# Order of the weight loads in a mixture-of-experts loop: down before gate and up

### What is the reference?

```python
# routed_experts: every token goes to 8 of 64 experts (D = 1024, EXPERT_DIM = 256)
def expert_block(acc, inp):
    tok, w, e = inp
    rows = h_pad[tok]
    y = swiglu(rows, w_gate[e], w_up[e], w_down[e])   # (silu(rows @ gate) * (rows @ up)) @ down
    return acc.at[tok].add(y * w[:, None]), None
```

### What was edited?

In the loop, the wait for the down buffer and the issue of the down load now stand ahead of the wait for the gate and up buffers and their two loads. The pairs of loads, their tiles, buffers and waits are the same.

```diff
             with sp.Fori(0, NTILES // 2 - 1) as pair:
                 i = 2 * pair
                 for b in range(2):
+                    load_down(i + (b + 2), b, i + (b + 1))
                     load_gate_up(i + (b + 4), b, 2 * i + (2 * b + 6))
-                    load_down(i + (b + 2), b, i + (b + 1))
             load_down(NTILES - 1, 0, NTILES - 2)
```

### What did one profiled run look like?

The page is one execution under the profiler, slowest core; times in us unless marked ns, Lnnn a source line. Parts: engine busy times, 40 slices in busy tenths (PEclk is TensorE's granted clock), DMA queues, the critical chain, the costliest instruction groups (busy, mean ns, idle before and its releaser), DMA issues.

```text
span 2759.7 us, 33228 instructions
## 1 busy us (share of the span) xinstructions
PE 2590.5 (94%) x9614; PEld 1657.7 (60%) x9614; DVE 1696.4 (61%) x1994; ACT 1218.4 (44%) x1613; POOL 765.3 (28%) x848
## 2 busy tenths in 40 slices
PE   4999999989999999999948999999999999999997
PEld 3445545533333666645416777777677777777775
DVE  6022234477776111133636888887888888888887
ACT  3012123256665111011005666665565666666664
POOL 0000000033442000011273443343443443434443
PEclk9999998889999999999878999999999999999999
DMA  7010010021112111131126887889879756765666
GB/s 276 8 31 15 16 31 23 0 92 61 61 50 65 46 46 46 67 128 46 56 100 229 254 258 212 235 261 319 272 221 294 212 139 187 194 160 132 160 157 155
DMA packets 135661, 366.92 MB, mean 133 GB/s; under 512 B 21104, under 2 KB 68208, under 8 KB 112816
## 3 DMA queue, kind: packets, MB, share of 16 engines
q1 hardware_dynamic: 96736, 265.63, 26.5%
q0 software_dynamic: 38864, 100.52, 18.2%
HBM read 539.94 MB, written 75.69 MB: 223 GB/s over the span
## 4 chain that ended last, share of the span: by engine, by line
PE 68%; DVE 9%; DMA 8%; issue 6%; POOL 3%; ACT 3%; SPq 2%; DVEq 0%; ACTq 0%; POOLq 0%
PE ps L573 65%; DMA region<-in_w_e_down 7%; DVE gate_up_parts L1476 3%; POOL slot_table L1616 3%; PE ps L763 2%; ACT gate_up_parts L1013 1%; SPq L529 1%; DVE tmp L1107 1%; DVE rows_low L1470 1%; DVE down_parts L1458 0%; PE ps L781 0%; SPq L524 0%; DMA region<-in_w_ada 0%; SPq L525 0%; ACT region L839 0%
## 5 line engine op out<-in xcount | busy, mean ns | idle before, releaser
L573 PE MATMUL ps<-region 128*128 128x512 f32 (+8 forms) x2988 | 1211.4, 545 | 16.4 <-DVE region L1304 7.0
L573 PEld LDWEIGHTS ps<-region 128*128 128x128 f32 (+2 forms) x2988 | 516.1, 192 | 534.2 <-issue 446.5
L573 PE MATMUL ps<-gate_up_parts,rows_high 128*128 128x512 f32 x2032 | 648.6, 401 | 18.9 <-DVE rows_low L1470 18.8
L1476 DVE TENSOR_TENSOR gate_up_parts<-gate_up,gate_up_parts 128x2048 fp32r<-128x2048 f32 x256 | 574.8, 2288 | 10.7 <-ACT gate_up_parts L1013 10.7
L1013 ACT CAST gate_up_parts<-gate_up 128x2048 fp32r<-128x2048 f32 x256 | 477.5, 1922 | 39.2 <-DMA out_rows<-region 38.9
L573 PEld LDWEIGHTS ps<-gate_up_parts,rows_high 128*128 128x128 f32 x2032 | 379.4, 192 | 97.0 <-issue 19.0
L573 PE MATMUL ps<-gate_up_parts,rows_low 128*128 128x512 f32 x1016 | 401.9, 396 | 0.0
L1650 POOL DMA_INDIRECT out_rows<-region,tmp x127 | 254.9, 2007 | 393.7 <-DVE region L1465 242.2
L839 ACT ACTIVATE region<-ps 128x256 f32<-128x256 f32 (+4 forms) x275 | 123.1, 449 | 518.8 <-PE ps L573 509.6
L1465 DVE SCALAR_TENSOR_TENSOR region<-ps,tmp,region 128x1024 f32<-128x1024 f32 x127 | 162.9, 1283 | 112.9 <-PE ps L573 112.8
L573 PE MATMUL ps<-down_parts,act_high 128*128 128x512 f32 x508 | 221.3, 517 | 4.1 <-issue 3.0
(11 more groups left out here) (220 smaller groups left out, 2386.0 us busy)
## 6 DMA issues: line engine op xcount, KB each, us to landing
gate_up<-in_w_e_gate SPq DMA_DIRECT2D x128, 1024.0 KB
gate_up<-in_w_e_up SPq DMA_DIRECT2D x128, 1024.0 KB
region<-in_w_e_down SPq DMA_DIRECT2D x127, 1024.0 KB
region<-in_w_ada SPq DMA_DIRECT2D x12, 2048.0 KB, 8.9
region<-in_w_in SPq DMA_DIRECT2D x36, 512.0 KB, 4.2
region<-in_x SPq DMA_DIRECT2D x16, 512.0 KB, 14.9
out_rows<-region SPq DMA_DIRECT2D x9, 512.0 KB, 2.6
region<-in_w_in SPq DMA_DIRECT2D x2, 2048.0 KB, 22.4
```

Source lines behind the costliest of these rows:

```text
L573: return pe.matmul(o, l, r, start=start, stop=stop, skip_group_check=skip)
L1476: dve.tensor_tensor(gu_lo[b][:, :, ks, :], e_gu[b][:, :, ks, :], gu_hi[b][:, :, ks, :].bitcast(F32), ALU.subtract).then_inc(w_lo, 1)
```

### How fast was the old version?

| | us |
|---|---|
| median of 3 runs | 2746.13 |
| lowest, highest | 2742.10, 2753.51 |
| profiled execution, its own time | 2761.41 |
| profiled execution, span | 2759.7 |
| TensorE busy in the span | 2590.5 |
| DMA bytes in the span | 366.92 MB |

### What happened to the run time?

Slower: a run takes 1.9% more time than it did.

| | before | after |
|---|---|---|
| median, us | 2751.24 (6 runs, 2742.10 to 2754.17) | 2801.10 (6 runs, 2799.36 to 2812.24) |
| span of the profiled execution, us | 2759.7 | 2799.2 |
| granted TensorE clock, of full speed | 0.962 | 0.958 |

The ratio is 1.0193, with a 95% interval of 1.0171 to 1.0215: about 50 us slower. The bytes moved are the same, 366.92 MB.

A forecast was written before the change was run, and what follows sets the result against it. The prediction took TensorE as the limit in the expert loop, with about 20 us at most to gain from better-timed loads. It added 5 us for backed-up places: 2746 + 5 = 2751 us, range 2732 to 2772.

The forecast's parts named there:

- The wait for down weights disappears, and the lateness moves to gate and up: ScalarE's 88.1 us wait in 29 places goes, since 1 MB no longer queues behind 2 MB; gate and up become late.
- Gate leaves 4.4 us later, about 12.3 us into the step, down where it was: Sync engine's issues: down kept in place by its product wait, gate and up after it, near 1817.3 instead of 1812.95.
- The issue work between down and gate: Sync engine: gate and up leave about 1.5 us after down because of its issue work.
- The window for the three megabytes shrinks from 10.5 to 9.4 us: Time from first issue to the last moment 3 MB must have landed for the casts: 1.1 us less.
- Where the queue is backed up, its rate decides; ten places at 0.5 us each: Weight loads: order changes nothing in a backed-up queue; perhaps ten starts of new-expert runs add 0.5 us each, +5 us.
- At most 20 us can come from better-timed loads: Expert loop: TensorE's two large waits, 11.2 + 9.4 = 20.6 us between 1760 and 2760 us, cap any gain.
- ScalarE takes late gate and up weights better, and the 20 us come back: Strongest opposing case: the activations' move stands ahead of these weights, so most of 20.6 us returns, about 2728 us.

### Why the prediction missed the size

The forecast was 2751 us, in practice no change, with a chance of 25% for slower. Measured were 2801 us, 50 us more.

**Main cause.** In the sync engine's program, gate and up now stand behind the wait for the down product, a buffer that they don't use. They leave 12.3 to 12.6 us after the start of a step (a step takes 9.69 us) instead of 7.85 us, and land too late for their cast two steps on. With the same order but no down weights moved in the loop the kernel took 2758.9 us, against 2710.4 us for the old order without them: 48.5 us, the size of the whole loss, with no down bytes in play. With the old order of the loads and only the wait moved ahead, it took 2846.3 against 2745.4 us; there the down weights, issued last, were late (ScalarE waited 221.0 us for them, before 119.5).

Step by step, what the prediction said:

- *The wait for down weights disappears, and the lateness moves to gate and up.* Right. ScalarE's wait for down fell from 119.5 us in 37 places to 2.8 us in 8, and its wait for up weights rose from 0.3 to 114.9 us in 48, over the loop from 1500 us on.
- *Gate leaves 4.4 us later, about 12.3 us into the step, down where it was.* Right: gate left at 12.3 us with gate and up alone and at 12.6 us with all three matrices, 4.4 and 4.7 us later than before; down left 0.4 us earlier. The issue work between down and gate was put at 1.5 us and took 2.35 us; that the gate issue came out right is in part that down left earlier.
- *The window for the three megabytes shrinks from 10.5 to 9.4 us.* The difference was right, the level not. After the change, a weight cast at 2.22 us instead of 0.82 us into its step made the next step 0.53 us longer, so the weight cast can slip to about 1.7 us; carried back over ScalarE's order, the down cast, which starts at 7.67 us when nothing is late, can slip to about 10.1 us. The windows are then 9.69 − 7.85 + 10.1 = 11.9 us before and 19.38 − 10.25 + 1.7 = 10.8 us after.
- *Where the queue is backed up, its rate decides; ten places at 0.5 us each.* This is the step that failed. The term stood at 5 us, and no row showed its ten places or its 0.5 us; and that the order changes nothing was wrong, as 48.5 us with no down weights moved show. The term priced the shrinking window alone, and took it for rare. A visit that loads all three matrices landed 13.5 − 11.9 = 1.6 us late before, and 14.4 − 10.8 = 3.6 us late after: 2.0 us more, at 26 places. And it left out the visits with gate and up alone, which had hardly been late (one of 27 before, by 0.3 us): they leave at 12.3 us, land 9.3 us later at 21.6, and the limit is 19.38 + 1.7 = 21.1, so 0.5 us at 23 places. That is an estimate of 52 + 12 = 64 us of waiting. The steps of the profiled executions show 39.5 us, about 12 of which are the lower clock (next point), so the estimate is too high. A part of the excess is that it counts each visit as if it stood alone: three of the 26 visits with all three matrices cast in time, all with lengthened steps between issue and cast. How the rest divides was not settled.
- *TensorE's clock.* The prediction had no term for it. Behind the waits the granted clock fell to 1.2 GHz for parts of 11 steps after the change and of 6 before, the first step of the loop left out. A step of 10.81 us at full clock took 12.42 us where the granted clock was 0.86. The estimate from the granted clock of all steps is 11.9 us before and 23.9 us after: 12 of the 39.5 us.
- *At most 20 us can come from better-timed loads.* Also wrong. It took TensorE's two waits between 1760 and 2760 us, 20.6 us, for the loop's whole loss. The steps' lengths show 53 us before, and with the old order and no down weights moved the kernel ran 35 us faster than before (2710.4 against 2745.4).
- *ScalarE takes late gate and up weights better, and the 20 us come back.* It is the other way round. By the limits above, a down cast can slip from 7.67 to 10.1 us, 2.4 us, before a step grows; a weight cast can slip from 0.82 to 1.7 us, 0.9 us. ScalarE's waits for weights stayed the same in sum, 119.8 us before and 117.7 us after, while the step lengths above 9.69 us grew from 53 to 93 us.

With all three matrices to load, the landing itself takes about 0.9 us longer after the change (13.5 to 14.4 us from first issue to the cast). Gate and up alone do not land more slowly: from gate issue to the last packet of the load it takes 8.75 us before and 8.57 us after, in the median of 27 visits. They are late because they leave later. What a load can meet on its way is shown by one visit with gate and up alone. After the change they leave at 2588.66 us, together with the scatter-add of the tile's result. The DMA answer for 2594 to 2598 us (queue: packets, MB, share of 16 engines):

```profile
q0 software_dynamic: 112, 0.46, 58.6%
q1 hardware_dynamic: 88, 0.59, 44.6%
```

Queue 1 holds the weight loads, queue 0, in these 4 us, the scatter. In the same visit before, 2555 to 2559 us, the load had the engines to itself:

```profile
q1 hardware_dynamic: 207, 1.56, 95.5%
q0 software_dynamic: 4, 0.00, 0.1%
```

It moved 1.56 MB in 4 us alone and 0.59 MB in 4 us beside the scatter. In this visit, issued at 7.85 us, it was through 6.98 us later, as the scatter's data began to move; issued at 12.3 us, its tail overlapped the scatter and it took 8.57 us. But this load is one of the two fastest of the 27 before: others met gathers and scatters there too (0.41 MB of queue 0 beside the median load before, 0.30 MB after), and the median time did not grow. The scatter suffers: over the loop, from 1500 us on, its median from issue to landing is 9.2 us, against 7.5 us before.

```profile
out_rows<-region,tmp POOLq DMA_INDIRECT x125, 9.2
```

The Trainium skill, "DMA: Bandwidth & Descriptors", section "Issuing engines are not separate DMA queues", says that transfers started by different engines run on the same 16 DMA engines and interleave. The trace agrees: from 2594 to 2598 us both queues moved bytes, and their shares of the 16 engines, 58.6% and 44.6%, add up to all of them.

With the table values (expert and condition) read ahead of the wait, so that gate and up left 1.4 us earlier, the kernel took 2807 us, no better than 2801. The packets show why. Where down is loaded too, gate's first bytes wait for down's: they move 15.6 instead of 15.9 us into the step, and the last of the group comes at 24.1 against 24.0 us. Gate and up alone took 9.9 us from issue to last packet instead of 8.6, and were through at 21.0 us in both kernels. Beside these loads queue 0, gathers and scatters, moved 0.49 MB in the median, against 0.30 MB: the ten loads with less than 0.25 MB beside them took 7.8 us, the other 17 took 10.8 us. So what the earlier issue won, the traffic beside it took. That it is the cause is argued from this relation; no run took the gathers or scatters away, and their share in the loss was not tried by itself.

### What carries over to other kernels?

An engine that issues loads works through its waits in order, so a load stands behind every wait ahead of it, also those for buffers that it doesn't touch: before swapping two loads, find in the trace when each wait is met, and let the load whose buffer is free first go first. Price such a swap for each kind of visit (both loads, either one alone) as the new landing against the last moment at which nothing downstream moves, and multiply by how often that kind occurs. A wait of an engine off the critical path can be traded for another of the same size that costs more: 119.5 us of waits for down became 114.9 us for up weights, and the kernel lost 50 us. Look at the granted clock of the lengthened steps as well: here it held about 12 of 39.5 us.

### What did the runs show that was not expected?

- A weight cast 3.9 us late cost two steps: the one in which it fell, and 1.1 us in the next (11.57 and then 10.81 us against 9.69), because VectorE makes the rows' low part only behind the product. A cast 1.4 us late cost only the next step, 0.53 us.
- A step behind such a wait took 10.81 us where the granted TensorE clock stayed at full speed and 12.42 us where it was 0.86 of it.
- Beside a scatter-add a weight load moved 0.59 MB in 4 us, alone 1.56 MB, while the scatter moved only 0.46 MB: together 1.05 MB in the time in which the load alone moved half as much again.
- An issue 1.4 us earlier changed the sum of ScalarE's waits for gate and up from 116.8 to 118.5 us: a later issue by 4.4 us had moved the landing of gate and up alone by 4.4 us (16.6 to 20.95 us into the step), an earlier one by 1.4 us did not move it at all.
